# Two RMS norms split by halves of the tokens, with the tail of the matmuls before each and the head of those behind it split the same way

**Profiler page.** The page is one execution under the profiler, slowest core; times in us unless marked ns, Lnnn a source line. Parts: engine busy times, 40 slices in busy tenths (PEclk is TensorE's granted clock), DMA queues, the critical chain, the costliest instruction groups (busy, mean ns, idle before and its releaser), DMA issues.

```text
span 1100.6 us, 12567 instructions
## 1 busy us (share of the span) xinstructions
PE 1059.7 (96%) x4860; PEld 874.3 (79%) x4860; DVE 525.2 (48%) x669; ACT 367.0 (33%) x498; POOL 71.7 (7%) x58
## 2 busy tenths in 40 slices
PE   3999999999999979998999999979999999999998
PEld 2888888888888869887888887858888888888886
DVE  5766564655653363678565555353333333332221
ACT  6532323232121233574544433333232323222211
POOL 0000000000000000751000003200000000000000
PEclk9999999999999989999999999979999999999999
DMA  9864545454763213222121121313222232222222
GB/s 353 307 240 158 224 167 215 175 194 155 243 246 105 102 37 115 88 77 77 39 76 57 57 80 74 115 38 115 87 104 98 93 107 83 91 79 92 91 87 94
DMA packets 28874, 138.56 MB, mean 126 GB/s; under 512 B 3248, under 2 KB 3504, under 8 KB 20912
## 3 DMA queue, kind: packets, MB, share of 16 engines
q1 hardware_dynamic: 28848, 138.23, 35.1%
HBM read 136.12 MB, written 2.10 MB: 126 GB/s over the span
## 4 chain that ended last, share of the span: by engine, by line
PE 88%; DVE 5%; POOL 3%; ACT 1%; DMA 1%; issue 1%; SPq 0%; DVEq 0%; POOLq 0%; ACTq 0%
PE bank L434 28%; PE bank L436 28%; PE bank L435 28%; PE bank L690 2%; DMA ada_first<-w_ada 1%; POOL window L1691 1%; PE bank L706 1%; DVE qk_tok L1275 1%; POOL u_pad L1697 1%; DVE w_lo L1116 1%; POOL window L1696 1%; PE bank L672 1%; ACT w_hi L777 0%; POOL h L1720 0%; DVE mvar L1383 0%
## 5 line engine op out<-in xcount | busy, mean ns | idle before, releaser
L434 PE MATMUL bank<-h_hi,w_hi 128*128 128x512 f32 x928 | 365.6, 394 | 5.8 <-DVE h_lo L1223 2.8
L436 PE MATMUL bank<-h_lo,w_hi 128*128 128x512 f32 x928 | 363.0, 391 | 0.0
L435 PE MATMUL bank<-h_hi,w_lo 128*128 128x512 f32 x928 | 362.7, 391 | 0.0
L1116 DVE TENSOR_TENSOR w_lo<-w_raw,w_hi 128x2048 fp32r<-128x2048 f32 (+3 forms) x96 | 197.2, 2054 | 175.7 <-ACT w_hi L777 175.6
L434 PEld LDWEIGHTS bank<-h_hi,w_hi 128*128 128x128 f32 x928 | 175.3, 189 | 46.1 <-issue 6.1
L777 ACT ACTIVATE w_hi<-w_raw 128x2048 fp32r<-128x2048 f32 (+3 forms) x96 | 164.4, 1713 | 123.9 <-PE bank L436 71.9
L436 PEld LDWEIGHTS bank<-h_lo,w_hi 128*128 128x128 f32 x928 | 175.1, 189 | 37.1
L435 PEld LDWEIGHTS bank<-h_hi,w_lo 128*128 128x128 f32 x928 | 175.5, 189 | 36.1
L434 PE MATMUL bank<-act_hi,w_hi 128*128 128x512 f32 x352 | 139.2, 396 | 0.0
L435 PE MATMUL bank<-act_hi,w_lo 128*128 128x512 f32 x352 | 139.2, 396 | 0.0
L436 PE MATMUL bank<-act_lo,w_hi 128*128 128x512 f32 x352 | 139.2, 396 | 0.0
(11 more groups left out here) (182 smaller groups left out, 891.3 us busy)
## 6 DMA issues: line engine op xcount, KB each, us to landing
w_raw<-w_ffn_in SPq DMA_DIRECT2D x41, 1024.0 KB, 4.8
ada_raw<-w_ada SPq DMA_DIRECT2D x56, 512.0 KB, 5.4
w_raw<-w_ffn_out SPq DMA_DIRECT2D x32, 704.0 KB, 4.1
w_raw<-w_mix SPq DMA_DIRECT2D x21, 1024.0 KB, 4.8
ada_first<-w_ada SPq DMA_DIRECT2D x16, 512.0 KB, 12.7
w_raw<-w_ffn_in SPq DMA_DIRECT2D x6, 512.0 KB, 12.9
x_tok<-x_rows SPq DMA_DIRECT2D x4, 512.0 KB, 6.6
x<-x_t SPq DMA_DIRECT2D x4, 512.0 KB, 5.5
```

Source lines behind the costliest of these rows:

```text
L434: nc.tensor.matmul(dst, a_hi, b_hi, start=start, stop=False)
L435: nc.tensor.matmul(dst, a_lo, b_hi, start=False, stop=False)
L436: return nc.tensor.matmul(dst, a_hi, b_lo, start=False, stop=stop)
L1116: nc.vector.tensor_tensor(w_lo[slot][:, 0:size], w_raw[slot][:, 0:size], w_hi[slot][:, 0:size].bitcast(F32), ALU.subtract).then_inc(lo_don ...
```

**Starting point.**

| | before |
|---|---|
| time, median of 3 (lowest to highest) | 1102.74 us (1102.68 to 1102.83) |
| profiled execution: time, span | 1102.72 us, 1100.6 us |
| TensorE matmuls (PE) busy | 1059.7 us (96%) |
| VectorE (DVE) busy | 525.2 us (48%) |
| ScalarE (ACT) busy | 367.0 us (33%) |
| GpSimd (POOL) busy | 71.7 us (7%) |
| split of a weight chunk: low part on VectorE (L1116), high part on ScalarE (L777), mean | 2054 ns, 1713 ns |
| chain that ended last, by engine | PE 88%, DVE 5%, POOL 3% |

**Task.**

```python
def reference(x, c, ...):
    h = modulate(rms_norm(x, norm_ffn1), mod[:, 0, 0], mod[:, 0, 1])
    x = x + 0.5 * mod[:, 0, 2][:, None, :] * swiglu(h, w_ffn1_in, w_ffn1_out)

    h = modulate(rms_norm(x, norm_mix), mod[:, 1, 0], mod[:, 1, 1])
    u_pool, q_lat, kv_lat, k_rope, g_pool, g_mla = split(h @ w_in)
    ...
    x = x + mod[:, 1, 2][:, None, :] * (merged @ w_out)

    h = modulate(rms_norm(x, norm_ffn2), mod[:, 2, 0], mod[:, 2, 1])
    x = x + 0.5 * mod[:, 2, 2][:, None, :] * swiglu(h, w_ffn2_in, w_ffn2_out)
```

**Change tried.**

- The last tile of FFN 1's output, and the last two of `w_out`, are made in two halves of 256 tokens. The norm's steps (sum, 1/rms, spreading, scaling, high and low part) work on 256 tokens each; `norm_sum` and `norm_wide` of a half are put between matmuls of the other half or of the stage behind.
- The squares of the last tile(s) are not added by GpSimd: for the first half VectorE adds them (`add_last`), for the second TensorE takes them in as further matmuls in `norm_sum`.
- The latent projections have 224, 224 and 224 columns. Groups 0 and 1 run on the first two token tiles, then on the other two; group 2 on all four.
- The first two chunks of FFN 2 run first on the first half of the tokens, then on the second. The second chunk's raw, high and low parts lie in a region of their own (`w0_raw`, `w0_hi`, `w0_lo`), loaded while `w_out` runs.
- The first mixer chunk is split in two pieces while the last tile of FFN 1 is still being multiplied.

```diff
 TOK = S // P
 ATTN_SCALE = 1.0 / HEAD ** 0.5
-LAT_COLS = [(0, 256), (256, 256), (512, 160)]
+LAT_COLS = [(0, 224), (224, 224), (448, 224)]
...
+HALF = S // 2
+LAT_ORDER = [(0, 0), (0, 1), (1, 0), (1, 1), (0, 2), (0, 3), (1, 2), (1, 3), (2, 0), (2, 1), (2, 2), (2, 3)]
+SQUARES_BY_POOL = [0, 7, 13]
+RSTD_BANK = [None, (4, 7), (6, 7)]
...
-        diag = scaled[:, 1, :]
+        scaled_half = [scaled[:, i // 2, HALF * (i % 2):HALF * (i % 2) + HALF] for i in range(4)]
+        sq_last = place("sq_last", [P, 2, 2, HALF], at=phase_at)
+        diag = place("diag", [P, 2, HALF], at=phase_at + 4096)
         c_wide = place("c_wide", [P, D], at=scaled_at + 4096)
...
-            def norm(l):
-                pe.wait_ge(ssq_ready, l)
-                for t in range(4):
-                    last = nc.tensor.matmul(STAT_BANK[:, t:t + 1], ssq[:, t * P:(t + 1) * P], ones[:, 0:1],
-                                            start=True, stop=True)
+            def half_cols(hf):
+                return slice(HALF * hf, HALF * hf + HALF)
+            def norm_sum(l, hf):
+                pe.wait_ge(sq_added, SQUARES_BY_POOL[l])
+                if hf:
+                    pe.wait_ge(sq_last_done, 2 if l == 1 else 6)
+                else:
+                    pe.wait_ge(sq_last_added, 1 if l == 1 else 3)
+                for t in (2 * hf, 2 * hf + 1):
+                    col = STAT_BANK[:, t:t + 1]
+                    last = nc.tensor.matmul(col, ssq[:, t * P:(t + 1) * P], ones[:, 0:1], start=True, stop=hf == 0)
+                    for mm in range(l * hf):
+                        last = nc.tensor.matmul(col, sq_last[:, hf, mm, t % 2 * P:(t % 2 + 1) * P], ones[:, 0:1],
+                                                start=False, stop=mm == l - 1)
                 last.then_inc(stat_ready, 1)
-            def norm_wide(l):
-                pe.wait_ge(diag_ready, l)
-                nc.tensor.matmul(bank[4][:, :], ones, diag, start=True, stop=True).then_inc(rstd_wide, 1)
+            def norm_wide(l, hf):
+                pe.wait_ge(diag_ready, 2 * (l - 1) + hf + 1)
+                nc.tensor.matmul(bank[RSTD_BANK[l][hf]][:, half_cols(hf)], ones, diag[:, hf, :], start=True, stop=True)\
+                    .then_inc(rstd_wide, 1)
...
+                def up_half(s, hf, k):
+                    hi, lo = ((w_hi[0], w_lo[0]), (w0_hi, w0_lo))[s]
+                    for gu in range(2):
+                        cols = slice((gu * KD + k) * P, (gu * KD + k + 1) * P)
+                        last = product(bank[2 * s + gu][:, half_cols(hf)], (hi[:, cols], lo[:, cols]),
+                                       (h_hi[:, k, half_cols(hf)], h_lo[:, k, half_cols(hf)]), k == 0, k == KD - 1)
+                    return last
+                def up_by_halves():
+                    pe.wait_ge(lo_done, n0 + 1)
+                    pe.wait_ge(gu_evac, NF + 1)
+                    for k in range(KD):
+                        pe.wait_ge(half_ready[0], KD + k + 1)
+                        up_half(0, 0, k)
+                        if k == 2:
+                            norm_sum(2, 1)
+                        if k == 7:
+                            norm_wide(2, 1)
+                    pe.wait_ge(spare_lo, 1)
+                    pe.wait_ge(gu_evac, NF + 2)
+                    for k in range(KD):
+                        up_half(1, 0, k)
+                    for s in range(2):
+                        for k in range(KD):
+                            if s == 0:
+                                pe.wait_ge(half_ready[1], KD + k + 1)
+                            last = up_half(s, 1, k)
+                        last.then_inc(pe_used, 1)
                 if f == 0:
                     first_up()
                 else:
-                    up(0, True)
+                    up_by_halves()
+                    n0 -= 1
...
+                def down_last():
+                    pe.wait_ge(out_evac, KD)
+                    for hf in range(2):
+                        for half in range(2):
+                            pe.wait_ge(lo_done, n0 + NF + 14 + half + 1)
+                            for k in range(NFH):
+                                cols = half_cols(hf)
+                                last = product(bank[5 + hf][:, cols], w_tile(half, k),
+                                               (act_hi[0][:, half * NFH + k, cols], act_lo[0][:, half * NFH + k, cols]),
+                                               half + k == 0, half * k == NFH - 1)
+                                if hf == 1 and half == 0 and k == 4:
+                                    norm_sum(1, 0)
+                            if hf:
+                                last.then_inc(pe_used, 1)
+                                if half == 0:
+                                    norm_wide(1, 0)
+                            elif half:
+                                last.then_inc(tail_done, 1)
...
+                def lat_part(r, k, cg, t):
+                    n = LAT_COLS[cg][1]
+                    last = product(bank[r % 8][:, 0:n], h_pair(k, toks(t)), w_cols((MIX_CHUNK + cg) % 2, k * n, n),
+                                   k == 0, k == KD - 1)
+                    if k == KD - 1:
+                        last.then_inc(lat_ready, 1)
+                for k in range(KD):
+                    if k < 4:
+                        pe.wait_ge(half_lo_done, 2)
+                    else:
+                        chunk(LAT_AT)
+                    pe.wait_ge(half_ready[0], k + 1)
+                    for t in range(2):
+                        lat_part(t, k, 0, t)
+                    if k == 1:
+                        norm_sum(1, 1)
+                    if k == 7:
+                        norm_wide(1, 1)
+                chunk(LAT_AT + 1)
+                for t in range(2):
+                    for k in range(KD):
+                        lat_part(2 + t, k, 1, t)
+                for k in range(KD):
+                    pe.wait_ge(half_ready[1], k + 1)
+                    for t in range(2):
+                        lat_part(4 + t, k, 0, 2 + t)
+                for t in range(2):
+                    for k in range(KD):
+                        lat_part(6 + t, k, 1, 2 + t)
+                chunk(LAT_AT + 2)
+                for t in range(TOK):
+                    pe.wait_ge(lat_evac, t + 1)
+                    for k in range(KD):
+                        lat_part(8 + t, k, 2, t)
...
+                slot = chunk(WOUT_AT + 3)
+                for hf in range(2):
+                    for g in range(2):
+                        pe.wait_ge(out_evac, KD + 6 + 2 * hf + g - 1)
+                        at = (6, 7, 4, 5)[2 * hf + g]
+                        for k in range(KD):
+                            last = product(bank[at][:, half_cols(hf)], w_tile(slot, g * KD + k), h_pair(k, half_cols(hf)),
+                                           k == 0, k == KD - 1)
+                            if (hf, g, k) == (1, 0, 3):
+                                norm_sum(2, 0)
+                            if (hf, g, k) == (1, 1, 1):
+                                norm_wide(2, 0)
+                        if hf and g:
+                            last.then_inc(pe_used, 1)
+                        else:
+                            last.then_inc(tail_done, 1)
...
+            def last_square(l, hf, m, count):
+                if hf:
+                    act.wait_ge(out_evac, count)
+                else:
+                    act.wait_ge(tail_evac, count)
+                nc.scalar.activation(sq_last[:, hf, m - (8 - l), :], x[:, m, half_cols(hf)], ACT.Square)\
+                    .then_inc(sq_last_done, 1)
+            def norm_std(l, hf):
+                act.wait_ge(var_ready, 2 * (l - 1) + hf + 2)
+                nc.scalar.activation(std[:, 2 * hf:2 * hf + 2], var[:, 2 * hf:2 * hf + 2], ACT.Sqrt).then_inc(std_ready, 1)
+            def high(l, hf, m):
+                act.wait_ge(half_scaled[hf], KD * (l - 1) + m + 1)
+                nc.scalar.activation(h_hi[:, m, half_cols(hf)], scaled_half[2 * hf + m % 2], ACT.Identity,
+                                     bias=mod[:, 3 * KD * l + m:3 * KD * l + m + 1]).then_inc(half_high[hf], 1)
+            def mix_first(part):
+                act.wait_ge(raw_in[0], 16 * (MIX_CHUNK // 2 + 1 - RAW_LATER[0]))
+                act.wait_ge(pe_used, FFN_CHUNKS - 1)
+                n = MIX_SIZES[0] // 2
+                nc.scalar.activation(w_hi[0][:, n * part:n * part + n], w_raw[0][:, n * part:n * part + n], ACT.Copy)\
+                    .then_inc(hi_done if part else half_hi_done, 1)
+            def norm_mix():
+                last_square(1, 0, 7, 1)
+                norm_std(1, 0)
+                mix_first(0)
+                mix_first(1)
+                for m in range(4):
+                    high(1, 0, m)
+                mix_split(1)
+                last_square(1, 1, 7, KD + 2)
+                for m in range(4, KD):
+                    high(1, 0, m)
```

(182 more changed lines are left out.)

158 lines of the change are left out of this document (58 added, 100 removed).

**Predicted.** TensorE was taken to bound the kernel, with 26 us lost at two norms. The terms -26 + 1 (half width) + 4.5 (norm matmuls) + 6.5 (waiting) = -14 us gave 1088.7 us, range 1084.5 to 1095.

**Outcome.** Change in run time: -1.3%.

The changed kernel takes 1089.12 us (median of 4 runs, 1088.56 to 1089.81), beside 1102.78 us (1102.68 to 1104.37) for the kernel before on the same chip: the ratio is 0.9874, with a 95% interval from 0.9858 to 0.9889.

The account below looks back on a forecast made before the run.

Parts of the forecast that it names:

- 26 us in all: At both norms: TensorE idle 10.3 and about 11 us, then 2.2 and 2.8 us lost to clock, all on the path.
- The clock: Behind the norms: mean clock 0.77 over 9.7 us and 0.79 over 13.3 us, costing 2.2 and 2.8 us.
- The price of half width: Half-width matmuls around both norms: 0.116 us each, for 256 or 224 columns and half tiles; 1 us allowed in all.
- The norm's own matmuls: Sums and spreadings moved into TensorE's stream: 0.4 to 1.2 us per half sum, 0.5 per half spreading, 4.5 us together.
- What is left of the waiting: Short waits for VectorE: some 3.5 us at the first norm and 3 us at the second, 6.5 us in the sum.
- VectorE's step for a half tile: In both norms: scale and low part of a half tile take 0.84 us where TensorE's six matmuls need 0.7 us.
- The other side: Short waits keep the clock low through half-width work, some 150 matmuls per seam: 29 us more, about 1118 us; slower 0.05.

**Why the prediction was right, and where its terms were off.**

**What bounds the kernel, and the main cause.** The prediction said that TensorE bounds the kernel, that both norms leave it idle for 10 to 11 us and then at a lower clock, 26 us in all, and that placing the norm of one half behind the matmuls of the other takes most of that away. That is what happened. The stretches around the two norms went from 61.39 to 53.65 us and from 46.13 to 39.56 us, 14.3 us together, where 14 had been forecast. The main cause is the order of TensorE's stream: with all the narrow operations kept, and only the sum and spreading of the first half moved behind the second half's matmuls, the kernel took 1099.89 us (the kernel before 1104.28 us beside it), and 10.5 of the 14.3 us were gone. At the first norm TensorE was then busy 0.79 of 4.90 us, with a mean clock of 0.50 over the 8.9 us behind, where the changed kernel has no gap over 1.0 us.

**The clock.** The prediction put 5 us of the 26 down to the lower clock (means of 0.77 and 0.79 behind the norms). That idling lowers it is shown: with filler matmuls in the waits of the kernel before the clock stayed at 1.00, its upper level, 2.4 GHz. The Trainium skill, "TensorE: Matmul & The Clock Gate", section "What's actually happening", says that "the default state is throttled, and activity releases the throttle"; the trace agrees, 0.50 after the gaps against 1.00 with the fillers. But the kernel gained 3.9 us only (1100.35 beside 1104.28 us), and 2.5 of them came between the last product before a norm and the first behind it, where the spreadings and a sum ran faster. Behind the norms, where the prediction had put its 5 us, the full clock gave 1.3 us. There VectorE has 16 full-width operations and a weight chunk's low part to do, and TensorE, once faster, waited for it, 2.3 us in two waits. As a gain of its own this term was too large by the part that another engine takes once TensorE is faster; in the sum it did little harm, since the prediction put VectorE's waiting back in as a term apart.

**The price of half width.** The prediction allowed 1 us for all narrow matmuls, from a pace of 0.116 us read as window length over the number of matmuls, and took 224 and 256 columns as equal. Both were off, and they cancelled. The window counts matmuls that only overlap its edge; from start to start 256 columns took 0.120 us, and 512 took 0.227 us. The 288 half-width matmuls around the second norm took 0.119 us each, 34.3 us in place of 144 x 0.227 = 32.7 us: 1.6 us more. But 224 columns took 0.112 us, and 192 latent matmuls at 0.0083 us less save 1.6 us; the halved tile of FFN 1 costs nothing (132 matmuls at 0.115 for 66 at 0.233 us). With 256, 256 and 160 columns put back the kernel took 1090.61 us, 1.5 us more. The Trainium skill, in the same page, section "Wait — 56ns, not 53.3ns?", gives the distance of back-to-back matmuls at the upper clock as the columns over 2.4 GHz plus about 2.5 ns, by which 224 columns would be estimated at 0.096 and 256 at 0.109 us. These float32 matmuls, each with a weight load of its own, are slower, and 160 columns are no faster than 224 (0.112 us both); the measurement decides. In the last 11.20 us of the latent products, 224 columns wide, weight loads are busy all the time; but so they are (10.00 of 10.00 us) where the kernel before multiplies 256 columns at 0.120 us, so what sets these paces stays open.

**The norm's own matmuls.** Forecast were 4.5 us in the stream. By what they put between two products they take 2.6 us at the first norm and 3.1 us at the second, 5.7 us together. The second halves' sums, which also take in the last squares, are the costly ones: about 1.0 and 1.3 us.

**What is left of the waiting.** Forecast were 6.5 us of waiting, named as VectorE's, and nothing for the clock. Measured are 3.5 us of waits (0.7, 1.0, 1.5 and 0.3 us), and 3.4 us at the lower clock, in which 16 matmuls took 0.213 us instead of 0.112 us, 1.6 us more: 5.1 us. One of the four waits had not been seen: at half width a tile asks for its second weight slot in half the time, and TensorE waited 0.7 us for its low part. VectorE's step for a half tile, forecast at 0.84 us, took 0.96 us. That VectorE sets the pace there is shown: with the second half's sum placed two steps later its 1.0 us wait vanished, another of 1.4 us came in front of the fifth tile, and the time stayed (1089.62 us). And in a run that changed only the second chunk of FFN 2, the first norm had the same code and the clock at 1.00, and its stretch took 53.33 instead of 53.65 us: two waits for low parts, 0.7 us together, came in place of the lower clock. So by these two executions only 0.3 of the 1.6 us were a loss.

**The second chunk in the spare region.** It was not priced apart. With that chunk multiplied whole, the kernel took 1092.64 us, 3.5 us more: TensorE waited 1.8 us for the second half's first low part, and the clock was at its lower level for 3.4 us behind that.

**The other side.** The prediction's way to a slower kernel was that short waits keep the clock low through all half-width work, at 29 us. Around both norms together the clock was low for 3.4 us. A wait of 1.5 us at the second norm left it at 1.00 in the changed kernel, and was followed by 3.4 us at 0.51 with 256, 256 and 160 latent columns put back, where this place took 1.0 us more. In every run with the new order the lower clock lasted a few us and not through all of the half-width work.

The terms add up. Before, both stretches less their matmuls at full pace are 25.7 us of idling, norm matmuls and low clock. After, the same difference is 11.5 us: 5.7 for the norm's matmuls, 3.5 of waits, 1.6 by the lower clock, and 0.7 in slower first matmuls behind waits and other small pieces. The widths themselves save 0.1 us. That gives the 14.3 us measured. The forecast of 14 us had the waiting 1.4 us too large and the widths 1.1 us too dear, the norm's matmuls 1.2 us too small, and nothing for the 0.7 us of small pieces. These cancel, so that the number came so near is partly luck; the mechanism is as forecast.

**What to carry to other kernels.**

Where a reduction over a whole tile stands between two matmul stages, split the tokens, and put the steps of one half between the matmuls of the other; the order is worth more than the narrower operations. Count for how long the other engines are busy with the norm, and give TensorE at least that much work: here one further chunk, multiplied by halves, was worth 3.5 us. Before you book a clock loss as a gain, ask which engine would hold TensorE back once it runs at full clock.

**What the runs showed of the hardware.**

- A float32 matmul with its own weight load got no cheaper from 224 to 160 columns: 0.112 us at both, 0.120 us at 256 (0.115 us in FFN 1's last tile), 0.227 us at 512 (0.233 us in FFN 1's last tile), from start to start and all at the upper clock.
- The same waits lower the clock in one execution and not in another. At the first norm a wait of 1.0 us was followed by 3.4 us at 0.51 in the changed kernel, and by 1.00 in the run with FFN 2's second chunk multiplied whole; at the second norm a wait of 1.5 us was followed by 1.00 in the changed kernel, and by 3.4 us at 0.51 with 256, 256 and 160 latent columns. The time of one kernel moves with it: the changed kernel with the later sum took 1092.44 us with a mean clock of 0.993 and 1088.93 us with 0.996.
- A lower clock costs less than its share where another engine is close behind: 3.4 us at 0.51 went with a first norm's stretch only 0.3 us longer (53.65 against 53.33 us, one execution each), where the slower matmuls alone make 1.6 us.
- Outside the changed stretches the clock moved the time as well: from the first transposes of the attention to its first scores 9.3 us passed in the kernel before and 10.3 us in the changed one, with mean clocks of 0.82 and 0.74, which is the larger part of the 1.7 us lost there. It is no effect of the change: the kernel before with fillers took 10.3 us (0.74) and the changed kernel with 256, 256 and 160 latent columns 9.3 us (0.82).
